# Moving weight splits, statistics and filler work between engines and positions in a 12-stage transformer kernel

### What does this kernel compute?

```python
def dsa_block(qb, qib, wb):            # one block of 128 queries
    dots = einsum('bthd,bsd->bths', qib, k_idx)
    scores = einsum('bths,bth->bts', relu(dots), wb)
    _, sel = top_k(where(admissible, scores, NEG_BIG), 128)
    logits = q @ k[sel] * 64**-0.5 + rel_bias[bucket]
    return softmax(logits) @ v[sel]

x = x + mixer(rms_norm(x))
x = x + conv_ffn(rms_norm(x))          # (silu(gate) * up) @ w_down, width-3 convolutions
```

### What was edited?

It moves work without changing what is computed.

- Sparse attention: the seven low-part subtractions of `("dsa", ...)` go from GpSimd to VectorE; one stands ahead of the score loop, six at fixed places in the top-k chain (after 8 and after 16 steps of each of the three query blocks). The ScalarE copy for the first moves from inside the score loop to ahead of it.
- Residuals: the third accumulation is done after the update of tile 4, where it was done before the wait for that tile, behind a weight split.
- Hyena: the last inverse transform (`invert(7)`) runs ahead of the output projection, where it ran after four of the first pair's eight rows.
- Second attention: the value projection takes PSUM banks 0 and 1 in place of 2 and 3, and the query projections swap likewise; the split behind the last query projection stands ahead of the softmax loop instead of behind it.
- Feed-forward: the first seven loads of `ada_w` are issued at the start of the stage, where they were issued after the first two convolutions.
- `amid` for the HGRN residual is written differently and gives the same order.

```diff
--- before.py
+++ after.py
@@ -780,10 +780,9 @@
                     names = [("res", r, 2 * n + i) for i in range(2)]
                     then = [[("x", r, 2 * n + i)] for i in range(2)]
                     if amid and n == 0:
-                        rows, between = amid
-                        project(sem, keys[n], banks[n % 2], names, then, tile=tile, ready=ready, rows=range(rows))
-                        between()
-                        project(sem, keys[n], banks[n % 2], names, then, tile=tile, ready=ready, rows=range(rows, NT))
+                        project(sem, keys[n], banks[n % 2], names, then, tile=tile, ready=ready, rows=range(NT - 1))
+                        amid()
+                        project(sem, keys[n], banks[n % 2], names, then, tile=tile, ready=ready, rows=(NT - 1,))
                     elif r in NEXT and n == 3:
                         halved_end(sem, r, keys[n], banks, ready, tile, squared)
                     elif r == LAST and n == 3:
@@ -925,7 +924,7 @@
                     values(h)
                 head_sums(7)
                 residual("pe_hgrn", 1, [("hgrn", "out", j) for j in range(4)], ((2, 3), (4, 5)),
-                         lambda k: [("h", "mix", k, "hi"), ("h", "mix", k, "lo")], amid=(NT - 1, lambda: head_spread(7)))
+                         lambda k: [("h", "mix", k, "hi"), ("h", "mix", k, "lo")], amid=lambda: head_spread(7))
                 end("pe", "hgrn")
 
             def ffn(n):
@@ -1179,13 +1178,13 @@
                             [[("rot_sq", 2 * g + i)] for i in range(2)], ready=ready)
                     turn([2 * g, 2 * g + 1])
                 for tt in range(4):
-                    b = 2 + tt % 2
+                    b = tt % 2
                     wait_bank(b)
                     project_tokens(("attn", "v"), 0, 256, ps[b][:, 0:256], tt, ready).then_inc(
                         *mark("pe_attn", ("av_mm", tt), *([("used", ("attn", "v"))] if tt == 3 else [])))
                     freed[b] = [("av", tt)]
                 for c in range(4):
-                    project("pe_attn", ("attn", "q", c), (2, 3) if c % 2 else (0, 1), [("rot_mm", 4 + 2 * c + i) for i in range(2)],
+                    project("pe_attn", ("attn", "q", c), (0, 1) if c % 2 else (2, 3), [("rot_mm", 4 + 2 * c + i) for i in range(2)],
                             [[("rot_sq", 4 + 2 * c + i)] for i in range(2)], ready=ready)
                     turn([4 + 2 * c, 5 + 2 * c])
                 turn([])
@@ -1320,8 +1319,9 @@
                         tokens(i + 1)
                     if i + 2 < 8:
                         filters(i + 2)
+                invert(7)
                 residual("pe_hy", 14, [("hy", "out", j) for j in range(4)], ((2, 3), (4, 5)),
-                         lambda k: [("h", "hy_o", k, "hi"), ("h", "hy_o", k, "lo")], amid=(4, lambda: invert(7)))
+                         lambda k: [("h", "hy_o", k, "hi"), ("h", "hy_o", k, "lo")])
                 end("pe", "hy")
 
             begin()
@@ -1601,6 +1601,7 @@
                 r0 = FFN_R[n]
                 slot = 0
                 fence(before)
+                ada_load(n, 0)
 
                 def conv(cv, tile, b, dst, name):
                     wt, bias = cv
@@ -1615,10 +1616,6 @@
                             if p:
                                 act.wait_ge(*at("a", n, t - 2, "lo"))
                             conv(convs0, t, i, N.yg[i], "gate")
-                        if p == 0:
-                            ada_load(n, 0)
-                        for i in range(2):
-                            t = 2 * p + i
                             act.wait_ge(*at("gate", n, t))
                             act.activation(N.sg[i][:, :], N.yg[i][:, :], ACTF.Silu).then_inc(*mark("act_ffn", ("silu", n, t)))
                         ahead((stage, "gate", p))
@@ -1696,6 +1693,7 @@
                 act.copy(S.ki[:, :], ps[4][:, :]).then_inc(*mark("act_dsa", ("ki",)))
                 act.wait_ge(*at("wi_mm"))
                 act.copy(S.relu[0][0:8, :], ps[5][0:8, :]).then_inc(*mark("act_dsa", ("wi_row",)))
+                ahead(("dsa", "kw"))
                 act.wait_ge(*at("wi_turned"))
                 n = 0
                 for tt in range(1, 4):
@@ -1707,8 +1705,6 @@
                         act.activation(S.relu[n % 2][:, 0:keys], ps[(4, 5, 6)[n % 3]][:, 0:keys], ACTF.Relu).then_inc(
                             *mark("act_dsa", ("relu", n)))
                         n += 1
-                    if tt == 2:
-                        ahead(("dsa", "kw"))
                 for i in range(2):
                     act.wait_ge(*at("k_mm", i))
                     act.copy(S.k2[:, i, :], ps[i][:, :]).then_inc(*mark("act_dsa", ("dk", i)))
@@ -1769,12 +1765,11 @@
                     ahead(("attn", "kk", g))
                 for tt in range(4):
                     act.wait_ge(*at("av_mm", tt))
-                    act.copy(T.V[:, tt, :], ps[2 + tt % 2][:, 0:256]).then_inc(*mark("act_attn", ("av", tt)))
+                    act.copy(T.V[:, tt, :], ps[tt % 2][:, 0:256]).then_inc(*mark("act_attn", ("av", tt)))
                 ahead(("attn", "v"))
                 for c in range(4):
-                    turn([4 + 2 * c, 5 + 2 * c], (2, 3) if c % 2 else (0, 1), v("q_gain"))
-                    if c < 3:
-                        ahead(("attn", "q", c))
+                    turn([4 + 2 * c, 5 + 2 * c], (0, 1) if c % 2 else (2, 3), v("q_gain"))
+                    ahead(("attn", "q", c))
                 turn([], None, None)
 
                 def soften(u, e):
@@ -1785,7 +1780,6 @@
                                    accum_out=T.sm[:, c:c + 1]).then_inc(*mark("act_attn", ("exp", "attn", u, e), ("logits_read", "attn", u, e)))
 
                 attend("attn", T, soften)
-                ahead(("attn", "q", 3))
                 residual(10, [("attn", "out", j) for j in range(4)])
                 end("act", "attn")
 
@@ -2065,14 +2059,12 @@
                         else:
                             m = dve.scalar_tensor_tensor(x[:, j, :], ps[b][:, :], mod[:, scale + j:scale + j + 1], x[:, j, :], MUL, ADD)
                         m.then_inc(*mark("dve_x", ("x", r, j)))
-                        if stats and j in (2, 3):
+                        if stats and 2 <= j < 5:
                             accumulate(r, j - 1, gain)
                         if r == LAST:
                             gained(j, slice(0, L), ("xg", j))
                     if n < 3 or not stats:
                         ahead(keys[n])
-                    if stats and n == 1:
-                        accumulate(r, 3, gain)
                     if late and n == 2:
                         late()
 
@@ -2325,6 +2318,7 @@
                 dve.wait_ge(*at("cmin"))
                 dve.wait_ge(*at("cadd"))
                 dve.tensor_copy(S.masked[0], S.cadd[:, :]).then_inc(*mark("dve_dsa", ("sel", 0)))
+                meanwhile = [("dsa", "kk"), ("dsa", "v")] + [("dsa", "q", c) for c in range(4)]
                 for tt in range(1, 4):
                     o = S.sel[tt]
                     dve.wait_ge(*at("score", 8 * tt - 1))
@@ -2335,6 +2329,8 @@
                         dve.max(S.m8[:, :], o).then_inc(*step("eight", tt, k))
                         dve.wait_ge(*at("eight", tt, k))
                         dve.match_replace(o, S.m8[:, :], o, GONE).then_inc(*step("left", tt, k + 1))
+                        if k % 8 == 7:
+                            ahead(meanwhile[2 * (tt - 1) + k // 8])
                     dve.wait_ge(*at("left", tt, TOPK // 8))
                     dve.tensor_scalar(S.masked[tt], o, GONE, NEG, ALU.is_gt, MUL).then_inc(*mark("dve_dsa", ("sel", tt)))
 
@@ -2426,8 +2422,7 @@
 
                 for n in range(0, 12, 2):
                     turn([n, n + 1])
-                    if n < 10:
-                        ahead(("attn", "kk", n // 2) if n < 4 else ("attn", "q", n // 2 - 2))
+                    ahead(("attn", "kk", n // 2) if n < 4 else ("attn", "q", n // 2 - 2))
                     if n == 2:
                         ahead(("attn", "v"))
                 turn([])
@@ -2690,12 +2684,6 @@
                         pool.tensor_scalar(P, P, M.rs[:, c:c + 1], 1.0, MUL, MUL).then_inc(*mark(f"pool_{stage}", ("scaled", stage, u, e)))
 
             def dsa():
-
-                for key in [("dsa", "kw"), ("dsa", "kk"), ("dsa", "v")] + [("dsa", "q", c) for c in range(4)]:
-                    it = by_number[items[key]["i"] + NW]
-                    n, w = it["kt"] * it["n"], it["w"]
-                    pool.wait_ge(*at("hi", it["key"]))
-                    pool.tensor_tensor(wl[w][:, 0:n], raw[it["r"]][:, 0:n], wh[w][:, 0:n].bitcast(F), SUB).then_inc(*mark("pool_lo", ("lo", it["key"])))
                 scale("dsa", S)
                 end("pool", "dsa")
```

### What does the profiler show before the change?

How to read it: one execution, slowest core, us unless ns; L and a number is a source line. 1 busy time by engine, 2 the same in 40 slices (tenths; PEclk the granted TensorE clock), 3 DMA queues, 4 the chain that set the end, 5 groups by cost and what they waited for, 6 DMA issues and landing times.

```text
span 2845.6 us, 35576 instructions
## 1 busy us (share of the span) xinstructions
PE 2750.3 (97%) x14468; PEld 2231.2 (78%) x14468; DVE 1746.9 (61%) x2558; ACT 1030.7 (36%) x1498; POOL 121.8 (4%) x163
## 2 busy tenths in 40 slices
PE   7999899999999999999899999999999999999999
PEld 6877688888877588888776688888888788888887
DVE  4277657574668547574656747565665788653434
ACT  3244434242333534242434734232342222442322
POOL 0000000000014300000001400000000000000000
PEclk9999999999989999999999999999999999999999
DMA  6711024343223125343321016454432100333221
GB/s 163 163 45 45 30 85 156 126 141 115 75 70 110 31 70 168 129 137 108 100 77 36 1 60 204 162 180 146 139 100 85 34 23 26 104 119 101 92 82 53
DMA packets 262378, 276.84 MB, mean 97 GB/s; under 512 B 23559, under 2 KB 230919, under 8 KB 262216
## 3 DMA queue, kind: packets, MB, share of 16 engines
q1 hardware_dynamic: 232024, 219.51, 25.3%
q10 hardware_dynamic: 30192, 55.05, 6.1%
HBM read 267.19 MB, written 7.34 MB: 96 GB/s over the span
## 4 chain that ended last, share of the span: by engine, by line
PE 89%; DVE 5%; ACT 2%; DMA 2%; issue 1%; SPq 1%; ACTq 0%; DVEq 0%
PE ps L566 24%; PE ps L568 24%; PE ps L567 24%; PE ps L1242 3%; PE ps L875 2%; PE ps L1274 2%; PE ps L1006 2%; DMA sb<-in_hgrn_w_in 1%; PE ps L1201 1%; PE ps L1023 1%; PE ps L1220 1%; PE ps L1040 1%; SPq L2736 1%; PE ps L1109 1%; PE ps L624 1%
## 5 line engine op out<-in xcount | busy, mean ns | idle before, releaser
L566 PE MATMUL ps<-sb 128*128 128x512 f32 (+2 forms) x3460 | 1289.3, 373 | 29.8 <-ACT sb L1485 5.5
L567 PE MATMUL ps<-sb 128*128 128x512 f32 (+2 forms) x3460 | 1271.5, 367 | 0.0
L568 PE MATMUL ps<-sb 128*128 128x512 f32 (+2 forms) x3460 | 1271.4, 367 | 0.0
L566 PEld LDWEIGHTS ps<-sb 128*128 128x128 f32 (+1 forms) x3460 | 655.2, 189 | 159.2 <-issue 38.9
L568 PEld LDWEIGHTS ps<-sb 128*128 128x128 f32 (+1 forms) x3460 | 654.8, 189 | 111.5
L567 PEld LDWEIGHTS ps<-sb 128*128 128x128 f32 (+1 forms) x3460 | 655.5, 189 | 108.2 <-issue 1.2
L1921 DVE TENSOR_TENSOR sb<-sb 128x2048 fp32r<-128x2048 f32 (+1 forms) x189 | 422.4, 2235 | 347.3 <-ACT sb L1360 347.3
L1360 ACT ACTIVATE sb<-sb 128x2048 fp32r<-128x2048 f32 (+2 forms) x196 | 365.1, 1863 | 291.1 <-PE ps L568 272.5
L2199 DVE SCALAR_TENSOR_TENSOR sb<-ps,sb 128x511 f32<-128x511 f32 (+1 forms) x264 | 193.6, 747 | 126.9 <-ACT sb L1607 121.7
L1607 ACT ACTIVATE sb<-ps,sb 128x512 f32<-128x512 f32 x132 | 96.0, 777 | 274.2 <-PE ps L568 274.1
L2234 DVE SCALAR_TENSOR_TENSOR sb<-sb 128x512 f32<-128x512 f32 x168 | 126.0, 750 | 12.5
(11 more groups left out here) (232 smaller groups left out, 2197.7 us busy)
## 6 DMA issues: line engine op xcount, KB each, us to landing
sb<-in_ffn_w_up SPq DMA_DIRECT2D x88, 1024.0 KB, 5.1
sb<-in_ada_w ACTq DMA_DIRECT2D x192, 256.0 KB, 3.2
sb<-in_ffn_w_down SPq DMA_DIRECT2D x32, 1024.0 KB, 5.1
sb<-in_ffn_w_down SPq DMA_DIRECT2D x16, 768.0 KB, 4.6
sb<-in_hy_w_in SPq DMA_DIRECT2D x12, 1024.0 KB, 5.4
sb<-in_hgrn_w_in SPq DMA_DIRECT2D x8, 1024.0 KB, 11.2
sb<-in_hgrn_w_in SPq DMA_DIRECT2D x16, 512.0 KB, 5.4
sb<-in_dsa_w_in SPq DMA_DIRECT2D x6, 1024.0 KB, 5.3
```

Source lines behind the costliest of these rows:

```text
L566: pe.matmul(o, al, bh, start=f, stop=False, **kw)
L567: pe.matmul(o, ah, bl, start=False, stop=False, **kw)
L568: m = pe.matmul(o, ah, bh, start=False, stop=l, **kw)
```

### How fast was the old version?

| | |
|---|---|
| median of 3 runs | 2852.94 us (2847.41 to 2854.8) |
| the profiled execution | 2847.41 us, span 2845.6 us |
| TensorE busy | 2750.3 us, 97% |
| VectorE busy | 1746.9 us, 61% |
| ScalarE busy | 1030.7 us, 36% |
| GpSimd busy | 121.8 us, 4% |
| granted TensorE clock, mean | 0.986 |

### What happened to the run time?

New time over old: 1.0076, so slower.

The changed kernel took 2873.92 us (median of 4, 2871.63 to 2877.53) against 2853.87 us for the kernel before (median of 4 beside it). The ratio is 1.0076, 95% interval 1.0055 to 1.0096: 20 us slower, about 0.7%.

The account below looks back on a forecast made before the run. TensorE, busy for 97% of the span, was taken to set the end. Sparse attention 6, residuals 6, second attention 3 and the rest 1 made 16 us on 2853, given as 2868 us, range 2855 to 2880.

Parts of the forecast that it names:

- TensorE bounds the kernel, only its idle time counts: Whole kernel: TensorE is busy for 97% of the span, so an edit counts only by TensorE idle time opened or closed.
- The accumulation behind tile 4 costs 0.8 us in each of eight residuals, 6 us: Eight residuals: the third accumulation follows the x4 update, later than TensorE wants the sum; roughly 0.8 us each, 6 us.
- The sparse attention loses 6 us: Sparse attention: selection ends near 912 instead of 899.84, the softmax waits; with the second lock gone, about 6 us more.
- the count of the locks: Sparse attention: GpSimd subtractions locked VectorE out twice, steps of 4.43 and 3.62 us; both stalls go, about 7 us.
- The subtraction and copy ahead of the scores: Sparse attention: a seventh subtraction and its ScalarE copy stand ahead of the scores, 2 us net.
- the copy that left the score loop: Sparse attention: the copy leaving the score loop gives back about 1.5 us.
- Hyena's inverse: 0 to 1 us, it starts earlier and waits once: Hyena: the inversion starts earlier but waits once; 0 to 1 us together with value banks and earlier modulation loads.
- The earlier loads in the feed-forward stages cost nothing: Feed-forward: earlier modulation loads delay ScalarE where TensorE has slack; within the 0 to 1 us shared with Hyena and value banks.
- The copy and subtraction ahead of the last rotation: 3 us: Second attention: a copy and a subtraction (1.86 + 2.235 us) precede the last rotation; some slack is left, so 3 us.
- The value banks trade one wait for another: Second attention: value banks trade one wait for another; within the 0 to 1 us shared with Hyena and earlier loads.

### Why was the prediction right, and where its sum was wrong?

The prediction was 2868 us (2855 to 2880) and slower with a chance of 0.73; the kernel took 2873.92 us, 20 us slower than before. Direction and range held, but three of its terms were wrong and they cancelled in part, which is luck: the sum of its parts is not confirmed by its total. (Its 16 us on 2853 make 2869, not 2868.)

The main cause of the measured outcome is not one wait but TensorE made to wait at some fifteen places, since it was 97% busy and its work did not change. This is read from the lag, the start of one TensorE instruction after the change less its start before. Of 21.5 us more span, Hyena's tail is 5.9 us, the sums of squares in eight residuals 6.6 us, a lower clock at Hyena's start behind one of them 1.1 us, the starts of four feed-forward stages 5.9 us, the sparse attention 1.1 us, the second attention 1.6 us, and -0.8 us was there before any changed code.

- *TensorE bounds the kernel, only its idle time counts.* Right. Its busy time was 2750.3 us before and 2746.2 us after.
- *The accumulation behind tile 4 costs 0.8 us in each of eight residuals, 6 us.* Right, and a little short. With that edit alone the kernel was 0.14% slower (interval 0.05 to 0.24%), and the trace has 8 waits of 5.8 us together and one of 0.7 us; 0.45 us of them was there before. TensorE's sum stood 0.86 us waiting for an accumulation of 0.68 us that had just been put behind a 0.75 us update. Not foreseen was that TensorE's clock also fell at the start of Hyena, to a mean of 0.79 over 8 us where it had been 1.00, for 1.1 us more, in both kernels that have this edit and in none of the six without it.
- *The sparse attention loses 6 us.* Mis-sized. The way was right: the locks by GpSimd went, the selection ended later, and the softmax waited for it. The step that failed first is the count of the locks. The prediction took two (4.43 and 3.62 us on VectorE), but two more had stood inside the selection, where scalings of 128 x 256 and 128 x 384 took 2.32 and 2.41 us and now take 0.28 and 0.35 us: 4.1 us that it left out.

  Its other terms were close. The subtraction and copy ahead of the scores cost 1.8 us (2 foreseen), the copy that left the score loop gave 1.4 us back (1.5), VectorE waited 2.96 and 0.63 us ahead of the first two subtractions of the selection (4), and each of the six took 2.28 us. With 3.9 us for the first lock, the terms as it had them add up to an end of the selection near 914, where it had written near 912; it ended 8.4 us later than before (908.29 against 899.84).

  The price of that delay also left out two gains. The first lock had cost TensorE its clock: behind it, the 12 us from 828 to 840 had run at a mean granted clock of 0.68, a mix of 1.2 and 2.4 GHz, and the same work ran at 1.00 in the changed kernel. And the softmax made good part of its late start: its ScalarE table load of 1.28 us, which stood at 902.64 right ahead of the first exponential, now fell into the wait (896.46), and that exponential started 0.65 us behind the selection instead of 4.10 us. The stage cost 1 to 3 us: in the changed kernel the lag grew by 1.9 us across it, 0.8 us of which is the residual's sum, and with this part alone by 2.9 us.

With these subtractions moved alone the kernel was 0.17% slower (interval 0.05 to 0.29%), which is too wide to tell 3 us from 6. The Trainium skill, page "SBUF — State Buffer", section "Who interferes with whom", says that VectorE and GpSimd share one pair of ports under an exclusive lock, that a `tensor_scalar` in its two-port mode needs it, and that "the other fully blocks". This case's trace agrees: a VectorE scale of 128 x 512 that takes 0.49 us took 4.43 us beside a GpSimd subtraction of 4.50 us. It also shows what did not block: 15 of the 48 `max` and 16 of the 48 `match_replace` steps overlapped such a subtraction, with a longest of 0.696 us for `max` (0.697 us in the changed kernel, which has none) and 0.677 us for `match_replace` (0.680 us in the changed kernel).

- *Hyena's inverse: 0 to 1 us, it starts earlier and waits once.* Wrong. It was thought to wait for the folded product only. The inverse writes the PSUM banks of the inverse before it, and VectorE, in program order, reads those only after the last products. With the move alone TensorE stood idle for 5.28 us, then did in 8.82 us what takes 7.14 us; in the changed kernel the granted clock over 2428 to 2437 us was 0.79, against 1.00 for the same products before. Less an idle 1.02 us that went from the projection, that is 5.9 us, and the lag grew by 5.8 us. With the move and two free banks the loss was zero (ratio 0.9999, interval 0.9989 to 1.0008), with 1.07 us of waiting for the product left. Four rows of a projection had stood between the two inverses and covered the bank's release.
- *The earlier loads in the feed-forward stages cost nothing.* True of the loads: with them alone the kernel took the same time (ratio 1.0000, interval 0.9990 to 1.0011). But the prediction, and the description of the change, missed that the diff also merges ScalarE's two gate loops. With the merged loop alone, and the loads behind it, the kernel was 0.49% slower (0.33 to 0.66%, about 14 us), 9.7 us of it in 8 waits of TensorE for a bank. Scaling the second tile waits for the first tile's trip through VectorE and back. In the changed kernel the early loads keep the seven issues out of that chain, and 5.0 us of waits in four places are left, 5.9 us of lag.

The starts of the four stages in the changed kernel, ScalarE in ffn0 (tile 1's scale is L1608 at 420.44, where it had been at 416.86) and what TensorE then waits for:

```profile
419.90 0.63 ACT L1620 ACTIVATE sb<-sb 128x512 f32<-128x512 f32 x1 [0.49 <-DVE sb L2191]
420.44 0.76 ACT L1608 ACTIVATE sb<-ps,sb 128x512 f32<-128x512 f32 x1
422.80 0.63 ACT L1620 ACTIVATE sb<-sb 128x512 f32<-128x512 f32 x1 [1.60 <-DVE sb L2191]
...
422.91 0.47 PE L566 MATMUL ps<-sb 128*128 128x512 f32 x1 [0.84 <-DVE sb L2191]
```

- *The copy and subtraction ahead of the last rotation: 3 us.* Nearer 2 us, and not isolated. TensorE's wait there grew from 1.42 to 4.12 us:

```profile
1545.60 4.54 PE L1200 MATMUL ps<-sb 64*128 64x512 f32 x8 [4.12 <-ACT sb L1779]
```

The lag grew by 1.9 us at this rotation. Across the stage and its residual it grew by 2.4 us, and the same stage moved by up to 2.6 us in runs that did not touch it.

- *The value banks trade one wait for another.* So they did: one wait of 2.62 us became waits of 2.78 and 0.40 us, and the lag did not grow there (5.5 us ahead of them, 5.1 us behind). Neither part of the second attention was run alone, so its 1.6 us are read from one pair of traces.

### What carries over to other kernels?

Where one engine is 97% busy, price each moved piece by what frees the next buffer of that engine: check both the data and the PSUM bank, because the bank is released by another engine's program order and not by the data's. Read the diff for merged loops as closely as for moved lines; two loops over two tiles on one engine overlap another engine's latency, one loop over both does not. And a total that fits is no proof of its parts: here 3 to 5 us too much on one stage hid part of 11 us missed on two others, and running single parts alone is what showed it. Where one engine's instruction is seen held up by another's, look through the whole trace for its like: four had been, and two were counted.

### What did the runs show of the hardware?

- A wait of TensorE costs more than its length. Behind 5.28 us of idling the next 9 us ran at a mean granted clock of 0.79, and 32 products took 8.82 to 8.96 us for 7.14 us; before the change, the 12 us behind a wait of 3.55 us had 0.68. Behind the 11.93 us ahead of the sparse softmax, the granted clock from 910 to 915 us was 0.71; the kernel before had 0.66 in the same 5 us, so that one cost nothing against it. A wait of 1.07 us at the same place in Hyena left the clock of the 16 us around it at 1.00.
- The first 400 us vary by themselves. In the profiled executions the lag at 400 us was between -0.5 and +5.9 us, though all but the two with the later accumulation had the same code there; their mean granted clocks were 0.96 to 0.98 (0.97 in the kernel before). That is as large as most terms here, which is why the parts were read from the growth of the lag across a stage, not from spans.
- Issues on ScalarE's queue are not free for ScalarE: seven loads took 4.07 us, and its next activation began 3.49 us late with nothing else to wait for. Issued at the start of the stage, beside a copy of 1.90 us, they held the next activation up by 1.23 us, TensorE did not wait for it, and they cost nothing that the timing could see.
